# One-core decoder trunk: first products interleaved with the token turnings, rotation with Z half blocks between, round count read in the expert loop

**Trace summary.** The page is one execution under the profiler, slowest core; times in us unless marked ns, Lnnn a source line. Parts: engine busy times, 40 slices in busy tenths (PEclk is TensorE's granted clock), DMA queues, the critical chain, the costliest instruction groups (busy, mean ns, idle before and its releaser), DMA issues.

```text
span 2432.6 us, 40940 instructions
## 1 busy us (share of the span) xinstructions
PE 1992.7 (82%) x17382; PEld 1437.5 (59%) x17382; DVE 873.3 (36%) x1373; ACT 429.0 (18%) x863; POOL 162.0 (7%) x170
## 2 busy tenths in 40 slices
PE   7999999998999989888899998666666666666665
PEld 5999866767776878776799994222222222222222
DVE  5565552175235439200354344222222222222222
ACT  2100012330212210111234342111111111111101
POOL 0000000001000010211146310000000000000000
PEclk9999999999997989998999999888888888888887
DMA  5555442235323445432366578999999999999997
GB/s 165 152 156 172 130 138 70 74 100 141 88 72 94 132 122 155 127 88 71 105 191 204 201 258 341 420 422 422 422 422 422 422 422 422 422 422 422 422 422 291
DMA packets 355874, 592.65 MB, mean 244 GB/s; under 512 B 16992, under 2 KB 302176, under 8 KB 305552
## 3 DMA queue, kind: packets, MB, share of 16 engines
q1 hardware_dynamic: 332688, 565.97, 62.7%
q10 hardware_dynamic: 21792, 21.48, 2.6%
q0 software_dynamic: 1280, 3.54, 0.7%
HBM read 587.10 MB, written 3.87 MB: 243 GB/s over the span
## 4 chain that ended last, share of the span: by engine, by line
PE 51%; DMA 33%; DVE 7%; DVEq 3%; issue 2%; SPq 1%; ACT 1%; POOL 1%; POOLq 0%; ACTq 0%
PE bank L1942 26%; DMA arena<-in_e_up 19%; DMA arena<-in_e_down 12%; PE bank L1964 9%; PE bank L1628 4%; PE bank L1022 4%; DVE arena L602 1%; SPq L1547 1%; DVE arena L599 1%; DVEq L600 1%; PE bank L1654 1%; DVEq L647 1%; DVE arena L596 1%; DMA arena<-in_w_in 1%; DVEq L603 1%
## 5 line engine op out<-in xcount | busy, mean ns | idle before, releaser
L1942 PE MATMUL bank<-arena 128*128 128x256 f32 (+3 forms) x2944 | 694.1, 397 | 1.5 <-issue 1.5
L1942 PEld LDWEIGHTS bank<-arena 128*128 128x128 f32 (+2 forms) x2944 | 565.7, 195 | 123.6 <-issue 26.8
L1628 PE MATMUL bank<-arena 128*32 128x256 f32 x4096 | 321.9, 483 | 222.5 <-DMA arena<-in_e_up 222.5
L1628 PEld LDWEIGHTS bank<-arena 128*32 128x32 f32 x4096 | 164.0, 138 | 402.3 <-issue 226.4
L1840 DVE TENSOR_TENSOR arena<-arena,bank 128x512 f32<-128x512 f32 x264 | 169.7, 684 | 578.7 <-PE bank L1605 566.0
L2083 ACT ACTIVATE arena<-bank 128x256 f32<-128x256 f32 (+5 forms) x211 | 81.7, 388 | 905.1 <-PE bank L1942 657.4
L1654 PE MATMUL bank<-arena 128*32 128x512 f32 x1024 | 128.7, 623 | 68.6 <-DMA arena<-in_e_down 55.1
L1964 PE MATMUL bank<-tokens_upper,weights_upper 128*128 128x272 f32 (+2 forms) x592 | 172.9, 292 | 3.8 <-DVEq L2197 3.4
L1964 PE MATMUL bank<-tokens_lower,weights_upper 128*128 128x272 f32 (+2 forms) x592 | 172.2, 291 | 0.0
L1964 PE MATMUL bank<-tokens_upper,weights_lower 128*128 128x272 f32 (+2 forms) x592 | 172.0, 290 | 0.0
L1942 PE MATMUL bank<-parts_at 128*128 128x256 f32 x1152 | 137.7, 283 | 4.3 <-issue 4.3
(11 more groups left out here) (367 smaller groups left out, 1659.0 us busy)
## 6 DMA issues: line engine op xcount, KB each, us to landing
arena<-in_e_gate SPq DMA_DIRECT2D x64, 2048.0 KB, 29.4
arena<-in_e_up SPq DMA_DIRECT2D x64, 2048.0 KB, 32.8
arena<-in_e_down SPq DMA_DIRECT2D x64, 2048.0 KB, 31.0
arena<-in_w_in SPq DMA_DIRECT2D x116, 1024.0 KB, 5.2
arena<-in_w_branch SPq DMA_DIRECT2D x24, 1024.0 KB, 5.3
arena<-in_w_out ACTq DMA_DIRECT2D x16, 1024.0 KB, 7.6
arena<-in_w_q_up SPq DMA_DIRECT2D x8, 576.0 KB, 3.9
arena<-in_w_kv_up SPq DMA_DIRECT2D x4, 1024.0 KB, 4.9
```

The lines of the kernel that those rows point to most:

```text
L1628: mm = pe.matmul(psum[2][32 * q:32 * q + 32, 0:256], XGT[:, b, jj, 32 * m:32 * m + 32], w[:, :, k, 128 * q:128 * q + 128], start=h == 0 an ...
L1942: mm = pe.matmul(psum[m % 2][0:rows, 0:cols], lhs, rhs, start=first, stop=last)
```

**Timings so far.**

- time, median of 3: 2435.55 us (2433.55 to 2436.75)
- profiled execution: 2434.46 us, span 2432.6 us
- mean granted TensorE clock: 0.917
- TensorE matmuls busy: 1992.7 us, 82% of the span
- VectorE, ScalarE busy: 873.3 us (36%), 429.0 us (18%)
- DMA: 592.65 MB, mean 244 GB/s; 0.97 of the engines' time from 1400 us on

**Reference program.**

```python
def reference(x, meta_tokens, ...):
    h = jnp.concatenate([meta, x], axis=1)              # 272 tokens x 2048
    h = h + hybrid_mixer(rmsnorm(h, norm_mix[l]), w_in[l], ...)
    h = h + hierarchical_moe(rmsnorm(h, norm_ffn[l]), ...)   # 32 experts, top 2
    return rmsnorm(h, norm_final)[:, N_META:]

def hybrid_mixer(h, w_in, ...):
    proj = h @ w_in
    gq, gk, gv, gz, gb, ga, cq, ckv, kpe, rw, gate_logits = _split(proj, IN_SPLITS)
    y_a = gated_deltanet(gq, gk, gv, gz, gb, ga, ...)
    y_b = mla(cq, ckv, kpe, ...)        # attention; rotary on the last 64 of each query and on kpe
    y_c = rwkv7_time_mix(rw, ...)
    ...

def rotary(x, cos, sin):
    x1, x2 = jnp.split(x, 2, axis=-1)
    return jnp.concatenate([x1 * cos - x2 * sin, x2 * cos + x1 * sin], axis=-1)
```

**Modification.** Three places are changed. (1) `first_blocks` becomes `first_products(pe, k)`, called for group k-6 ahead of the turning of group k. The small first weights get buffers of their own (`WS`), VectorE splits them and the lower part of block 1 at group 2, and the weights of block 2 are split during the token groups (ScalarE the upper part at group 8, VectorE the lower at group 9). The meta tokens and the identity are loaded by SyncE's queue instead of ScalarE's. (2) The key is rotated first, Z block 0 is done in two halves between the rotations, the attention steps begin when their own pieces are rotated, and carry Z blocks 1 to 7 and RKV block 0, which the delta-rule stage then no longer does. (3) TensorE reads the round count inside the expert loop (fourth expert of each pass, second half) instead of behind it.

```diff
+            WS = [part(f"first_weights_{h}", 256) for h in ("upper", "lower")]
...
+        ROT, ROT_BANK = (4, 0, 1, 2, 3), (4, 5, 4, 5, 6)
...
-            for j in range(RKV_EARLY):
+            for j in range(1, RKV_EARLY):
                 rkv_block(pe, j)
...
                         for h in range(2):
                             c = 3 * j + h
+                            if j == 3 and h:
+                                n_rounds = rounds(pe)
                             pe.wait_ge(eld[(c + 1) % 4], (r * (NE // 4) + i) * 80 + expert_loads(c))
...
-            one_round(0)
-            n_rounds = rounds(pe)
+                return n_rounds
+
+            n_rounds = one_round(0)
...
+            sp.dma_start(XM[0:META], meta).then_inc(ldm, 16)
+            sp.dma_start(CONST[:, 0:128], con[:, 0:128]).then_inc(ldm, 16)
...
-        def first_blocks(pe):
...
+        def first_products(pe, k):
+
+            if k == 0:
+                pe.wait_ge(s_ws, 2)
+            pe.wait_ge(s_hts, k + 1)
+            for n, width, parts_of in ((0, 16, WS), (1, 128, WP[1])):
+                w = [p[:, :].rearrange("p (k n) -> p k n", k=KT) for p in parts_of]
+                for j, (lhs, h) in enumerate(((0, 0), (1, 0), (0, 1))):
+                    mm = pe.matmul(psum[n][0:width, 0:T], w[lhs][:, k, :], ht_part(h, k),
+                                   start=k == 0 and j == 0, stop=k == KT - 1 and j == 2)
+                if k == KT - 1:
+                    mm.then_inc(pdone, 1)
+
+        def z_half(pe, j, half):
+
+            n, m = N_Z + j, M_Z + j
+            if half == 0:
+                weights(pe, n)
+                pe.wait_ge(pev, m - 1)
+            w = ring[:, n % 4, :].rearrange("p (k n) -> p k n", k=KT)
+            for k in range(8 * half, 8 * half + 8):
+                mm = pe.matmul(psum[m % 2][:, 0:SEQ], w[:, k, :], HT[:, k, META:T], start=k == 0, stop=k == KT - 1)
+            if half:
+                mm.then_inc(pdone, 1)
...
-            for k in range(KT):
+            for k in range(KT + 6):
+                if k >= 6:
+                    first_products(pe, k - 6)
+                if k >= KT:
+                    continue
...
-            first_blocks(pe)
...
-            for i in range(5):
+            for x in range(5):
+                i = ROT[x]
                 pe.wait_ge(pev, M_QUP + 4 * i + 4 if i < 4 else M_SMALL + 12)
-                if i >= 2:
-                    pe.wait_ge(s_rotd, i - 1)
+                if x in (2, 3):
+                    pe.wait_ge(s_rotd, x - 1)
...
+                if x in (1, 3):
+                    z_half(pe, 0, x // 2)
             pe.wait_ge(pev, M_Z)
...
+                    if i < 3:
+                        pe.wait_ge(s_rotd, 3 + i)
...
-                if i % 2 and i < 16:
-                    in_block(pe, N_Z + i // 2, M_Z + i // 2, lo=META)
+                if i % 2 and i < 14:
+                    in_block(pe, N_Z + i // 2 + 1, M_Z + i // 2 + 1, lo=META)
+                if i == 15:
+                    in_block(pe, N_RKV, M_RKV)
...
-            act.dma_start(CONST[:, 0:128], con[:, 0:128]).then_inc(ldm, 16)
-            act.dma_start(XM[0:META], meta).then_inc(ldm, 16)
...
-                if k == 0:
-                    act.wait_ge(wld[1], 16)
-                    act.activation(WP[1][0][:, :], ring[:, 1, :], ACT.Copy).then_inc(s_htu, 1)
+                if k in (1, 8):
+                    n = 1 if k == 1 else 2
+                    act.wait_ge(wld[n], 16)
+                    act.activation(WP[n % 2][0][:, :], ring[:, n, :], ACT.Copy).then_inc(s_htu, 1)
...
-                if k == 1:
-                    split(0, 16)
-                    v.wait_ge(s_htu, 2)
-                    v.tensor_tensor(WP[1][1][:, :], ring[:, 1, :], WP[1][0][:, :].bitcast(F32), ALU.subtract)
+                if k == 2:
+                    v.wait_ge(wld[0], 16)
+                    v.tensor_copy(WS[0][:, :], ring[:, 0, 0:256])
+                    v.drain()
+                    v.tensor_tensor(WS[1][:, :], ring[:, 0, 0:256], WS[0][:, :].bitcast(F32), ALU.subtract)
+                    v.drain().then_inc(s_ws, 1)
+                if k in (2, 9):
+                    n = 1 if k == 2 else 2
+                    v.wait_ge(s_htu, 3 if n == 1 else 11)
+                    v.tensor_tensor(WP[n % 2][1][:, :], ring[:, n, :], WP[n % 2][0][:, :].bitcast(F32), ALU.subtract)
                     v.drain().then_inc(s_ws, 1)
...
-            for n in range(2, 15):
+            for n in range(3, 15):
                 split(n, {11: 64, 14: 32}.get(n, 128))
```

More of the change, by code:

```diff
@@ L193, in program @@
             HTP = [[part(f"tokens_{h}{g}", KT // 4 * T) for g in range(4)] for h in ("upper", "lower")]
-            part("between_the_parts", 3 * 8 * SEQ + KT * SEQ - 2 * KT * T, F32)
+            part("between_the_parts", 3 * 8 * SEQ + KT * SEQ - 2 * KT * T - 512, F32)
+            WS = [part(f"first_weights_{h}", 256) for h in ("upper", "lower")]
             WP = [[part(f"weights_{h}{b}", 2048) for h in ("upper", "lower")] for b in range(2)]
@@ L1966, in split_block @@
             mm.then_inc(pdone, 1)
-        def first_blocks(pe):
-            pe.wait_ge(s_ws, 2)
-            w = [[WP[n][h][:, 0:KT * width].rearrange("p (k n) -> p k n", k=KT) for h in range(2)] for n, width in ((0, 16), (1, 128))]
-            for k in range(KT):
[L1973 to L1979, removed]
+        def first_products(pe, k):
[19 more added lines that the diff above has]
+                mm.then_inc(pdone, 1)
         @block.tensor
@@ L2028, in _ @@
                                                   k == 0, k == 3) for k in range(4)])
-            for i in range(5):
+            for x in range(5):
+                i = ROT[x]
                 pe.wait_ge(pev, M_QUP + 4 * i + 4 if i < 4 else M_SMALL + 12)
-                if i >= 2:
-                    pe.wait_ge(s_rotd, i - 1)
+                if x in (2, 3):
+                    pe.wait_ge(s_rotd, x - 1)
                 rhs = QPE[0:64, 2 * i:2 * i + 2, :] if i < 4 else KPE[0:64]
-                pe.matmul(psum[4 + i % 2][0:64, 0:512 if i < 4 else T], con_("rot", 64), rhs,
+                pe.matmul(psum[ROT_BANK[x]][0:64, 0:512 if i < 4 else T], con_("rot", 64), rhs,
                           start=True, stop=True).then_inc(s_rot, 1)
-            pe.wait_ge(s_rotd, 5)
+                if x in (1, 3):
+                    z_half(pe, 0, x // 2)
             pe.wait_ge(pev, M_Z)
@@ L2086, in _ @@
         def _(act):
-            act.dma_start(CONST[:, 0:128], con[:, 0:128]).then_inc(ldm, 16)
-            act.dma_start(XM[0:META], meta).then_inc(ldm, 16)
             act.wait_ge(zeroed, 1)
             act.activation(stats[:, 393:394], stats[:, 392:393], ACT.Sqrt)
+            act.wait_ge(ldx[0], 16)
+            act.activation(XJ[:, :], XT[:, 0, :], ACT.Square, accum_out=stats[:, 0:1])
+            act.drain()
             act.wait_ge(ldm, 32)
             act.activation(XJ[0:META, :], XM[0:META, :], ACT.Square, accum_out=stats[0:META, 2:3])
-            act.drain()
-            act.wait_ge(ldx[0], 16)
-            act.activation(XJ[:, :], XT[:, 0, :], ACT.Square, accum_out=stats[:, 0:1])
             act.drain()
@@ L2134, in _ @@
                     evac(act, m + 2 + a, VT[0:r, a, 256 * j:256 * (j + 1)], rows=r, cols=256)
+            evac(act, M_Z, ZR[:, 0, :], cols=SEQ)
             for i in range(18):
@@ L2142, in _ @@
                                    accum_out=stats[:, 12 + i % 2:13 + i % 2]).then_inc(a_ex, 1)
-                    if i % 2:
-                        evac(act, M_Z + i // 2, ZR[:, i // 2, :], cols=SEQ)
+                    if i % 2 and i < 14:
+                        evac(act, M_Z + i // 2 + 1, ZR[:, i // 2 + 1, :], cols=SEQ)
+                    if i == 15:
+                        act.wait_ge(s_conv, 24)
+                        rkv_evac(act, 0)
                 if i >= 2:
@@ L2205, in _ @@
                 if k:
-                    v.wait_ge(s_htu, k + (k > 1))
+                    v.wait_ge(s_htu, k + (k > 2) + (k > 9))
                     v.tensor_tensor(ht_part(1, k - 1), HT[:, k - 1, :], ht_part(0, k - 1).bitcast(F32), ALU.subtract)
                     v.drain().then_inc(s_hts, 1)
-                if k == 1:
-                    split(0, 16)
-                    v.wait_ge(s_htu, 2)
-                    v.tensor_tensor(WP[1][1][:, :], ring[:, 1, :], WP[1][0][:, :].bitcast(F32), ALU.subtract)
+                if k == 2:
[8 more added lines that the diff above has]
+                    v.tensor_tensor(WP[n % 2][1][:, :], ring[:, n, :], WP[n % 2][0][:, :].bitcast(F32), ALU.subtract)
                     v.drain().then_inc(s_ws, 1)
@@ L2252, in _ @@
                 mm.then_inc(s_conv, 1)
-            for i in range(5):
-                v.wait_ge(s_rot, i + 1)
+            for x in range(5):
+                i = ROT[x]
+                v.wait_ge(s_rot, x + 1)
                 if i < 4:
```

(4 more changed lines are left out.)

**Outcome.** New time over old: 0.9933, so faster.

The changed kernel took 2419.86 us (median of 4, 2415.93 to 2420.09) against 2435.19 us before (median of 4): 15.3 us less, ratio 0.9933 with a 95% interval of 0.9916 to 0.9951. The profiled execution took 2420.06 us, span 2418.2 us. The forecast was 2421 us.

A forecast was written before the change was run, and what follows sets the result against it. The prediction took TensorE to bound the kernel up to the expert stage, and DMA the expert stage except its tail. Gains of 9 + 4.5 + 2 = 15.5 us, less 1 us, gave 2421 us, range 2414 to 2429.

The forecast's parts named there:

- First products: First stage, up to block 2 and just behind it: earlier products and a recovered clock together save 9 us.
- the first term: First stage: products interleaved with turnings end near 39.7 us, and block 2 follows without a wait, 6.7 us sooner.
- The clock term: Between 40 and 60 us: 2 to 3 us lost at the lower granted clock, beyond idle time, should come back.
- Rotation and delta stage: Rotation filled with Z work gains, delta stage with one block less gives some back: net 4.5 us, not 10.
- its net of 4.5 us: Rotation gain of 3.5 us less 0.5 us, with TensorE leaving the delta stage's wait at 488 instead of 491 us.
- Tail: Between last expert product and combining, 3.75 us: if the round count read is most of it, 2 us come back.
- The feared case: Expert loop: the read holds TensorE in eight passes, delaying loads 2 us each; with cold delta stage 2441 us; slower 0.04.
- the 1 us taken off for small losses: Whole kernel: 1 us subtracted from the summed gain of 15.5 us for small losses.

**Why the prediction was right, and where its terms were off.**

**The main cause.** The kernel became 15.3 us faster (2435.2 to 2419.9 us) chiefly because TensorE starts block 2, the output block behind the first products, 5.1 us sooner and at full clock. Before, it ended the first products at 42.6 us, waited 3.8 us for VectorE's split of block 2's weights and started block 2 at 46.4 us, and from 46 to 52 us its granted clock was 0.50: 24 matmuls in 6 us. Now the first products are interleaved with TensorE's turnings of the tokens and end at 40.7 us, the weights are split by then, block 2 starts at 41.3 us with the clock at 1.00, and the rotation starts 7.8 us earlier. With both the interleaving and the early split undone the kernel took 2428.3 us, 8.5 us more (10.3 us if each of the two is taken against the runs of the kernel before beside it), and the rotation came 6.6 us later (357.94 against 351.35 us). With only the split put back behind the first products it took 2427.4 us, the 3.8 us wait was back, and the rotation came 3.5 us later. So the split is the larger part by either measure, but the medians and the traces do not agree on its size. Beside these 8.5 us, filling the rotation with products of Z block 0, together with the move of RKV block 0 (a projection block) from the delta stage into attention, brings 4.3 us (2424.2 us with both undone), and the read inside the expert loop about 1 us, of which only the trace can tell.

**First products, forecast 9 us, measured 7.8 us at the rotation.** The prediction said that block 2 would start at 39.7 us, 6.7 us earlier, and that 2 to 3 us lost at low clock would return. Block 2 came 5.1 us earlier, so the first term was 1.6 us too large: the products ended at 40.7 us, 1.0 us later than estimated (the work at full clock took 14.4 us from 26.3 us on, not 13.7), and block 2 had to wait another 0.6 us for ScalarE's copy of block 0, a wait that the longer one behind it had hidden. The clock term held: 7.8 less 5.1 is 2.7 us. The traces give it a price: from block 2's start to the rotation it takes 310.0 to 310.1 us where the clock was full behind the start, 311.6 us where its mean was 0.72 from 46 to 52 us, and 312.7 us where it was 0.50. It is the less certain term all the same. With the split put back alone, the same 3.8 us wait was followed by full clock (57 matmuls from 44 to 52 us); with both parts undone the clock did fall. The Trainium skill's page "TensorE: Matmul & The Clock Gate" (section "Why this matters for your kernels") advises against idle gaps between bursts of matmuls, since the array falls back to half clock; two of three traces with this wait agree and one does not. What decides it wasn't tested; the one that stayed at full clock is also the only one of them with products and turnings interleaved.

**The interleaving is the smaller part.** The prediction didn't part the two. With all turnings ahead of all first products, but the split still early, the rotation started only 0.9 us later, though the median was 2425.0 us, 5.1 us more. TensorE has little idle time among the turnings that products could fill (it is busy 1.87 of the 2.00 us from 24 to 26 us). Undone on top of the late split, the interleaving cost 3.0 us at the rotation, half of it by the clock, but 0.9 us by the medians (2427.4 to 2428.3 us, on two chips). Its share, 0.9 to 5.1 us, is not settled.

**Rotation and delta stage, forecast 4.5 us, measured 3.0 to 4.3 us.** With the rotation left unfilled and RKV block 0 back in the delta stage, the kernel took 2424.2 us, 4.3 us more. From before to changed, too, the lead grew by 4.3 us, from 7.8 us at the rotation to 12.1 us at the delta stage's first sum of squares. But that trace with both undone is only 3.0 us behind there, from the same start of the rotation; the trace of before lost time to a fall of the clock later in attention (one Z block took 8.82 us, not 7.17), which has nothing to do with the change. So part of the agreement with 4.5 us is luck.

The terms did not hold either. The prediction said that TensorE idles for most of 359 to 370 us and that the next Z block would start 3.5 us sooner against the rotation. TensorE was idle for 4.5 of these 11.0 us; the rotation's own products, at a mean clock of 0.68, took the rest. The gain up to that Z block was 1.1 us (13.8 us from 351.35 to 365.16, against 14.9 from 359.14 to 374.08). The forecast leaves 4.3 us beside the 7.2 us of Z work for the five rotation products and the first scores; at full clock the products took 4.5 us (a 64x512 float32 product shows as two rows of the trace, and two rotations fill 1.93 us) and the scores another 2.2 us. What made up for it was a term that the sum lacked, the clock behind the rotation: before, the idle rotation left TensorE at a mean clock of 0.67 from 370 to 380 us and Z block 0 took 8.45 us (9.25 us in the run with both undone); now it is 1.00 and a Z block takes 7.17 us. With the later fall of the clock in the trace of before, the lead at the delta stage's first product was 11.0 us, 3.2 us more than at the rotation, where the forecast had 3.0.

That the delta stage would give back most of the moved block was right in direction and nearly in size. The prediction had TensorE leave its wait there 3 us sooner and its net of 4.5 us leaves about 1.5 us for a low clock behind it. Measured, TensorE waited 5.35 us for the log decays and was 2.8 us further ahead after that wait than at the stage's first product; the low clock that followed (0.56 from 477 to 484 us) left 1.1 us of them.

**What the change gave away.** With RKV block 0 put back into the delta stage and all else kept, the kernel took 2412.5 us (2409.1 to 2415.1 us, against 2415.9 to 2420.1 us for the change), ratio 0.9906 (0.9885 to 0.9928) against 0.9933 (0.9916 to 0.9951), and its trace is 6.2 us ahead at the first sum of squares. The decay chain on ScalarE and VectorE takes 15.5 us behind the stage's first product in each of these traces, whatever TensorE does. Two blocks (17.4 us) cover it, one (9.2 us) doesn't, and attention's last odd step had only 0.43 us of wait for a filler to cover.

**Tail, forecast 2 us, measured 1.3 us in the traces of before and changed.** The prediction took the read of the round count to be most of the 3.75 us; 2.48 us of them stayed without it. Put behind the loop again, the read made the gap 3.48 us, against 2.48 to 2.77 us in the six traces with it in the loop. The feared case, that the read in the loop holds up the loads, did not come: the stretch of the expert loop is 913.0 us with the read inside and 913.0 us without.

**The total.** The forecast of 2421 us was 1.1 us off. The three terms of the traces, 7.8, 4.3 and 1.3 us, make 13.4 us, and the 14.4 us between the two traces come only with 1.0 us that arose between the first sum of squares and the last expert product, in code that did not change but for the read in the expert loop. Terms too large by 1.2 and 0.7 us were met by the 1 us taken off for small losses. So the sum is nearer than its terms deserve.

**What to carry to other kernels.**

A wait can cost more than its own length if the engine's clock falls behind it (2.7 us here beside a wait of 3.8 us), so look at the count of matmuls in the windows after a wait, not only at the wait; but don't book that part as certain, as a wait of the same length was once followed by full clock. Filler work is worth what it covers: before moving a block from one stage to another, take from the trace how long the other engines' chain runs at the place it leaves, and how long the wait is at the place it goes to. Here a block left the stage with a 15.5 us chain for a step with a 0.43 us wait, and by the traces that cost about 6 us of a gain of some 9 us.

**What the runs showed of the hardware.**

The granted clock of the same code differs from one execution to another: in identical attention code one execution had a mean granted clock of 0.87 over 60 us (242 matmuls), and took 119.4 us from the rotation to the delta stage, where another at 1.00 (275 matmuls) took 110.4 us. What sets it was not tested. Eight executions of one kernel spanned 2414 to 2431 us. So a difference of 5 us between medians was less telling here than the same point read in two traces, and a single trace can mislead on the clock.
